# A third raw weight slot in the bidirectional scan, one shared table of resets, and rotary halves exchanged through a doubled store

### What does this kernel compute?

```python
P = _in_proj(h, lp['w_in'])                 # h @ w_in, groups q, k, v, f, cs, co, gate
q = P['q'].reshape(B, T, HA, 2, DH_A)
k = P['k'].reshape(B, T, HA, 2, DH_A)
# rotary: within each 32 features of a head, two halves of 16
x1, x2 = xr[..., 0, :], xr[..., 1, :]
jnp.stack([x1 * c - x2 * s, x2 * c + x1 * s], axis=-2)
# the scan, forward and backward in time
sk = jnp.einsum('dbhvk,dbhk->dbhv', s, kk_t)
s = s * w_t[..., None, :] - sk[..., None] * b_t[..., None, :] + v_t[..., None] * k_t[..., None, :]
y = jnp.einsum('dbhvk,dbhk->dbhv', s, r_t)
```

### What was edited?

The scan stage's ring of raw weights has three slots where it had two, and one more load is issued ahead (`load(2)` at the start, `load(s + 3)` in the loop); the ring of split weights keeps two. The table of resets for the cumulative sum has one direction where it had two: the backward scan reads the forward table in forward order beside its reversed data. The buffer of exchanged rows is `ada_row`, an existing tile that this stage doesn't use. For query and key slots the result is stored twice in DRAM, the second copy 144 rows behind the first, so that a strided read of both copies gives the exchanged halves in four transfers of 32 partitions where there were eight of 16.

```diff
-        proj_d = nc.dram_tensor("proj_d", [N_PROJ, P, TOK], F32).ap()
+        TWIN = P
+        pair_d = nc.dram_tensor("pair_d", [N_PROJ, TWIN + 16 + P, TOK], F32).ap()
+        proj_d = pair_d[:, 0:P, :]
...
-            reset = sb(s2, "reset", [P, 2, GCOL])
+            reset = sb(s2, "reset", [P, GCOL])
...
-            rings = weight_rings(s2, 2, 2)
+            rings = weight_rings(s2, 3, 2)
...
-            rs = sb(s2, "turn_swapped", [P, SEQ])
+            rs = ada_row
...
-            swap = [(16 * b, 16 * (b ^ 1)) for b in range(8)]
+            stores = [sum(2 if q in turned else 1 for q in range(s % 2, s + 1, 2)) for s in range(len(slots))]
+            swapped = lambda j: pair_d[j, 16:16 + 2 * TWIN].rearrange("(w u z) t -> u w z t", w=2, z=32)[:, :, 0:16, 0:SEQ]
...
                     load(1)
+                    load(2)
                     def fetch(s):
...
-                        sp.wait_ge(sem(f"stored{s % 2}"), 16 * (s // 2 + 1))
+                        sp.wait_ge(sem(f"stored{s % 2}"), 16 * stores[s])
...
-                        sp.dma_start(rr[:, :], src[:, 0:SEQ]).then_inc(sem("turn_in"), 16)
-                        for at_p, from_p in swap:
-                            sp.dma_start(rs[at_p:at_p + 16, :], src[from_p:from_p + 16, 0:SEQ]).then_inc(sem("swap_in"), 16)
+                        sp.dma_start(rr[:, :], proj_d[slots[s][0], :, 0:SEQ]).then_inc(sem("turn_in"), 16)
+                        for u in range(4):
+                            sp.dma_start(rs[32 * u:32 * u + 32, :], swapped(slots[s][0])[u]).then_inc(sem("swap_in"), 16)
...
-                        if s + 2 < len(slots):
-                            load(s + 2)
+                        if s + 3 < len(slots):
+                            load(s + 3)
...
                         sp.dma_start(proj_d[j, :, 0:w], res[:, s % 2, 0:w]).then_inc(sem(f"stored{s % 2}"), 16)
+                        if s in turned:
+                            sp.dma_start(pair_d[j, TWIN + 16:TWIN + 16 + P, 0:SEQ], res[:, s % 2, 0:SEQ]).then_inc(sem(f"stored{s % 2}"), 16)
...
-                        pool.tensor_copy(rings[1][:, s % 2, :, :], rings[0][:, s % 2, :, :]).then_inc(sem("w_hi"), 1)
+                        pool.tensor_copy(rings[1][:, s % 2, :, :], rings[0][:, s % 3, :, :]).then_inc(sem("w_hi"), 1)
...
-                                        act.wait_ge(sem(f"stored{s % 2}"), 16 * (s // 2))
+                                        act.wait_ge(sem(f"stored{s % 2}"), 16 * stores[s - 2])
...
-                        dve.tensor_tensor_scan(L[:, rev], reset[:, d, rev], sg[d][:, rev], 0.0, ALU.mult, ALU.add).then_inc(sem("sums"), 1)
+                        dve.tensor_tensor_scan(L[:, rev], reset[:, :], sg[d][:, rev], 0.0, ALU.mult, ALU.add).then_inc(sem("sums"), 1)
```

More of the change, by code:

```diff
@@ L770, in _ @@
                     load(1)
+                    load(2)
                     def fetch(s):
                         n = turned.index(s)
-                        src = proj_d[slots[s][0]]
-                        sp.wait_ge(sem(f"stored{s % 2}"), 16 * (s // 2 + 1))
+                        sp.wait_ge(sem(f"stored{s % 2}"), 16 * stores[s])
                         if n:
                             sp.wait_ge(sem("rot_out"), 16 * n)
-                        sp.dma_start(rr[:, :], src[:, 0:SEQ]).then_inc(sem("turn_in"), 16)
-                        for at_p, from_p in swap:
-                            sp.dma_start(rs[at_p:at_p + 16, :], src[from_p:from_p + 16, 0:SEQ]).then_inc(sem("swap_in"), 16)
+                        sp.dma_start(rr[:, :], proj_d[slots[s][0], :, 0:SEQ]).then_inc(sem("turn_in"), 16)
+                        for u in range(4):
+                            sp.dma_start(rs[32 * u:32 * u + 32, :], swapped(slots[s][0])[u]).then_inc(sem("swap_in"), 16)
                     def put_rotated(s):
@@ L818, in split @@
                     def split(s):
-                        pool.wait_ge(sem(f"w_in{s % 2}"), 16 * (s // 2 + 1))
-                        pool.tensor_copy(rings[1][:, s % 2, :, :], rings[0][:, s % 2, :, :]).then_inc(sem("w_hi"), 1)
+                        pool.wait_ge(sem(f"w_in{s % 3}"), 16 * (s // 3 + 1))
+                        pool.tensor_copy(rings[1][:, s % 2, :, :], rings[0][:, s % 3, :, :]).then_inc(sem("w_hi"), 1)
                         split_lo(pool, sem, rings, s)
@@ L827, in rotate @@
                         pool.tensor_tensor(rr[:, :], rr[:, :], rope[:, 0, :], ALU.mult).then_inc(sem("rcos"), 1)
-                        pool.wait_ge(sem("swap_in"), 16 * len(swap) * (n + 1))
+                        pool.wait_ge(sem("swap_in"), 64 * (n + 1))
                         pool.tensor_tensor(rs[:, :], rs[:, :], rope[:, 1, :], ALU.mult).then_inc(sem("rsin"), 1)
@@ L1163, in scaled @@
                             dve.tensor_tensor(R[d][:, :], R[d][:, :], L[:, :], ALU.mult).then_inc(sem("fm"), 1)
-                    dve.memset(reset[:, :, :], 1.0).then_inc(sem("one"), 1)
+                    dve.memset(reset[:, :], 1.0).then_inc(sem("one"), 1)
                     dve.wait_ge(sem("one"), 1)
-                    dve.memset(g8(reset[:, 0, :])[:, :, 0:1], 0.0).then_inc(sem("one"), 1)
-                    dve.memset(g8(reset[:, 1, :])[:, :, C - 1:C], 0.0).then_inc(sem("one"), 1)
-                    dve.wait_ge(sem("one"), 3)
+                    dve.memset(g8(reset[:, :])[:, :, 0:1], 0.0).then_inc(sem("one"), 1)
+                    dve.wait_ge(sem("one"), 2)
                     for d in range(2):
```

### Where does the old version spend its time?

One profiled execution on the slowest core, in us unless ns is written; L12 is line 12 of the kernel. 1 busy time (PEld: TensorE's weight loads), 2 busy tenths in 40 slices (PEclk: granted clock), 3 DMA queues, 4 the chain that ended last, 5 costly groups with the idle time before them and its releaser, 6 DMA issues. The chain is left out here.

```text
span 4121.7 us, 80895 instructions
## 1 busy us (share of the span) xinstructions
PE 3571.3 (87%) x36124; PEld 2659.2 (65%) x36124; DVE 1515.8 (37%) x2207; ACT 997.4 (24%) x1690; POOL 1047.9 (25%) x641
## 2 busy tenths in 40 slices
PE   5979989999787777999899597998889877679987
PEld 4658878888556553888644376877778554448843
DVE  3243434432676244311101524454442663342112
ACT  3312212221464120322100141222121552213200
POOL 2122233333014011322100322243444022224401
PEclk9989999999999889999999798999999999889998
DMA  6653344343214141122243143344443222413321
GB/s 243 205 156 101 105 127 119 91 122 100 93 51 150 69 138 40 57 67 62 94 147 133 51 160 121 94 116 117 132 130 105 100 92 93 163 41 97 87 102 41
DMA packets 454724, 444.30 MB, mean 108 GB/s; under 512 B 19876, under 2 KB 373338, under 8 KB 447466
## 3 DMA queue, kind: packets, MB, share of 16 engines
q1 hardware_dynamic: 452794, 430.35, 33.3%
q10 hardware_dynamic: 1584, 8.78, 0.6%
HBM read 350.32 MB, written 88.74 MB: 107 GB/s over the span
## 5 line engine op out<-in xcount | busy, mean ns | idle before, releaser
L855 PE MATMUL ps<-I-280_h_hi,I-1958_w_hi 128*128 128x256 f32 (+1 forms) x832 | 302.1, 363 | 32.5 <-POOL I-1959_w_lo L329 32.5
L855 PE MATMUL ps<-I-281_h_lo,I-1958_w_hi 128*128 128x256 f32 (+1 forms) x832 | 285.7, 343 | 4.0 <-issue 4.0
L855 PE MATMUL ps<-I-280_h_hi,I-1959_w_lo 128*128 128x256 f32 (+1 forms) x832 | 285.7, 343 | 0.0
L855 PE MATMUL ps<-I-22095_h_hi,I-23492_w_hi 128*128 128x512 f32 (+1 forms) x544 | 216.8, 398 | 32.5 <-POOL I-23493_w_lo L329 30.5
L2074 PE MATMUL ps<-I-21346_w_down,I-18202_hf 128*128 128x512 f32 x528 | 234.1, 600 | 9.1 <-DMA I-21346_w_down<-in_ffn_down 9.1
L855 PE MATMUL ps<-I-22095_h_hi,I-23493_w_lo 128*128 128x512 f32 (+1 forms) x544 | 203.6, 374 | 0.3 <-issue 0.3
L855 PE MATMUL ps<-I-22096_h_lo,I-23492_w_hi 128*128 128x512 f32 (+1 forms) x544 | 203.6, 374 | 0.0
L855 PEld LDWEIGHTS ps<-I-280_h_hi,I-1958_w_hi 128*128 128x128 f32 x832 | 159.3, 192 | 55.5 <-POOL I-1959_w_lo L329 33.7
L2074 PEld LDWEIGHTS ps<-I-21346_w_down,I-18202_hf 128*128 128x128 f32 x528 | 99.2, 191 | 143.3 <-issue 133.3
L338 PE MATMUL ps<-I-18203_h_hi,I-18207_w_hi 128*128 128x512 f32 x704 | 179.7, 336 | 1.1 <-DVE I-18204_h_lo L380 1.1
L338 PE MATMUL ps<-I-18204_h_lo,I-18207_w_hi 128*128 128x512 f32 x704 | 179.5, 336 | 0.0
(11 more groups left out here) (824 smaller groups left out, 8169.3 us busy)
## 6 DMA issues: line engine op xcount, KB each, us to landing
I-1957_w_raw<-in_w_in SPq DMA_DIRECT2D x52, 512.0 KB, 4.7
I-23491_w_raw<-in_w_in SPq DMA_DIRECT2D x52, 512.0 KB, 5.0
I-21350_ada_w<-in_ada_w SPq DMA_DIRECT2D x24, 1024.0 KB, 4.9
I-18206_w_raw<-in_ffn_up SPq DMA_DIRECT2D x44, 512.0 KB, 3.9
I-37126_w_raw<-in_ffn_up SPq DMA_DIRECT2D x44, 512.0 KB, 3.9
proj_d<-I-1960_result SPq DMA_DIRECT2D x52, 384.0 KB, 2.8
I-482_ada_w<-in_ada_w SPq DMA_DIRECT2D x16, 1024.0 KB, 5.7
I-21346_w_down<-in_ffn_down SPq DMA_DIRECT2D x22, 512.0 KB, 5.9
```

Of the source, the lines that this page charges most:

```text
L855: m = pe.matmul(bank(6 + i % 2, n_c), w[:, k, :], hv[:, k, c0:c0 + n_c], start=k == 0 and v == 0, stop=k == KT - 1 and v == 2)
```

### How long did it take before?

| | |
|---|---|
| median of 3 runs | 4132.44 us (4118.54 to 4132.5) |
| the profiled execution's own time | 4123.52 us |
| span of its profile | 4121.7 us |
| TensorE matmul busy | 3571.3 us (87%) |
| VectorE, ScalarE, GpSimd busy | 1515.8, 997.4, 1047.9 us |
| granted TensorE clock, mean | 0.942 |
| DMA moved | 444.30 MB |
| scan stage, layer 0 | about 250 to 1040 us |
| scan stage, layer 1 | about 2500 to 3205 us |

### What was predicted before the run?

TensorE was taken to bound the scan stage. Two thirds of 28.6 us of waits plus 5 us of clock gave 24 us off 4118 to 4132 us, about 4106 us; predicted 4107 us, between 4088 and 4130 us.

### What happened to the run time?

Change in run time: +0.64%.

The changed kernel is slower: 4156.29 us median (4150.8 to 4166.41, 6 runs) against 4132.47 us (4118.54 to 4136.84, 6 runs) of the kernel before, a ratio of 1.0064 with a 95% interval of 1.0048 to 1.008. Its profiled execution took 4150.8 us and has a span of 4148.8 us.

A forecast was written before the change was run, and what follows sets the result against it.

The forecast's parts named there:

- TensorE sets the pace: Scan stage: TensorE is busy 618.61 of 705 us in layer 1; 28.6 us of its idle time for split weights is within reach.
- The wait of 6.38 us near 603 us: Layer 0 scan: a third raw slot issues the weight load one slot earlier, ahead of the burst, so this TensorE wait goes.
- About two thirds of it comes back as time: Scan stages: 28.6 x 2/3 us of TensorE's waits for split weights are saved, plus perhaps 5 us of clock: 24 us.
- Four reads for eight: Exchange in rotated slots: saves about half of 3.68 us of issue per slot, less one more store; mostly off the path.
- The burst delays more than weights: SyncE queue at group changes: next group's sums come late too (ScalarE waited 4.73 us); about a third of 28.6 us returns as waits.
- The shared resets: Scan stage's reset table, one direction for two: costs nothing.
- The strongest way to the slow side: One queue: second store and earlier loads cost 3 us at some ten group changes, about 4160 us; slower by over 0.5%: 0.06.

### Why was the prediction wrong?

It forecast 4107 us, 24 us less than before by its sum, with a range of 4088 to 4130 us. Measured were 4156.29 us, 24 us more.

**The main cause of the outcome** is the form of the four exchanged reads. Each reads two runs of 16 rows, and the trace shows 0.13 of the 16 DMA engines busy, as much as two of them, while these reads end. With the same four reads, sizes and places, but over 32 neighbouring rows (halves not exchanged), the kernel took 4102.42 us: 54 us less. With four runs of 8 rows it took 4131.12 us, between the two. With eight reads of 16 rows and the second store kept it took 4120.13 us, and without the second store 4113.84 us. By the Trainium skill, page "DMA: Bandwidth & Descriptors", section "Why a DMA increments its semaphore by 16 and not by 1", the number of engines is the largest one up to 16 that divides the slowest dimension of both access patterns, and the lowest-numbered ones are taken. Worked out from that rule, it is 2 for the changed reads, 4 for the reads of four runs and 16 for the others. The steady share of 0.13 agrees with it for two, and one microsecond at 0.24 for four; which engines they are, no run here shows. All these variants read the first copy alone, where the changed kernel takes half of its rows from the second; that this matters is not excluded by a run of its own.

**Point by point.**

- *TensorE sets the pace, and of its 63.0 us of idle time for split weights 28.6 us, those behind the first two slots, can be given back.* Right in kind, and too high for the third slot by itself. With the third slot and the old eight reads the idle time was 21.7 and 25.1 us in the two layers; beyond the first wait of each stage (14.7 and 14.9 us) 17.2 us were left, where there had been 32.0 us (28.6 us plus the 3.37 us of the second slot). With reads over neighbouring rows as well, 10.3 us were left.
- *The wait of 6.38 us near 603 us should go.* Right, also in the changed kernel: results there were stored 11.3 us earlier than before. But two later waits of layer 0 grew from 2.89 and 4.18 us to 6.77 and 7.32 us.
- *About two thirds of it comes back as time, with the clock 24 us.* Too high for the slot alone: with the exchange of before it brought 15 us (4129.18 to 4113.84 us, ratio 0.9951, interval 0.9934 to 0.9968), shared resets and moved row buffer included. By the profiles all of it came in layer 0, whose scan was 17 us shorter; layer 1's, from which the forecast counted on half, was 3.5 us longer. With four well spread reads and the second store the kernel gained 27 us (4102.42 us), part of it by the exchange. In the changed kernel the slot brought almost nothing: on two slots with the new exchange the time was 4160.47 us, 4 us more, with intervals that overlap.
- *Four reads for eight save about half of the 3.68 us of issue; it is mostly off the path.* **This step failed.** There was a saving in issue, 2.49 us for 3.68 at that place, a third and not half. But the step priced a transfer by what it costs to issue and left out how long it takes to land. At the group of reads issued near 2742 us in layer 1, GpSimd had its exchanged rows 1.4 us after the last of the eight was issued, and 5.9 us after the last of the four. Its wait for the exchanged rows rose from 33.8 to 73.0 us in layer 1, and the transfers behind them suffered: the stores of 256 KB that follow took 6.6 us to land for 2.4. The queue waits for those stores before it loads the next group's inputs, so the inputs came later (VectorE's wait 28.0 us for 19.7), and with them the scan's chain. "Off the path" was wrong as well: with eight reads replaced by four spread ones, the second store in both, the kernel gained 18 us (4120.13 to 4102.42 us), so the exchange was on the path in both directions.
- *The burst delays more than weights, and about a third comes back as such waits.* Right in kind, and larger. At three changes of group in layer 1 TensorE's wait for ScalarE's copies was 1.70, 5.66 and 0.98 us before, and 5.97, 10.35 and 5.60 us after: 4.3 to 4.7 us more each, about as much as the stores in front of the group's inputs took longer to land (4.2 us). In total it rose from 10.7 to 21.9 us.
- *The shared resets cost nothing.* No run separates them; the kernel with resets, buffer and third slot was faster than before.
- *The strongest way to the slow side: second store and earlier loads delay inputs and results in the one queue, 3 us at each of ten changes of group, about 4160 us.* The size came out right with the wrong culprit, and that is luck. Inputs and results were delayed, but by the reads' form; the second store was worth about 6 us, and the earlier loads made no kernel slower. The cost wasn't even either: the new exchange on two slots cost 7 us in layer 0 and 24 us in layer 1.

In layer 1's scan, 30 us longer than before, TensorE was busy for 15 us more (633.8 us for 618.6, with the same 12324 matmuls) and idle for 15 us more. Of single waits, that for split weights grew by 9 us and that for ScalarE's copies by 11 us, and others shrank. The busy time grew mostly in the projections' matmuls, by 13 us for the same 1632. The granted clock of 2500 to 3205 us fell from 0.95 to 0.93 of the full 2.4 GHz in the same stretch, so the waits seem to have cost time twice. Layer 0's scan ended 7 us earlier than before in the same kernel because the slot's gain is there: it brought 17 us with the old exchange and 14 us with the new one, while the reads' form cost 13 us in layer 0 and 34 us in layer 1 (changed kernel against that with neighbouring rows, one profile each). Why layer 1 gained nothing from the slot stays open.

### What carries over to other kernels?

Fewer transfers of the same bytes need not be cheaper. Here a pattern with a 2 in its outermost place kept two of 16 DMA engines busy, and the stores queued behind it took 6.6 us to land for 2.4. Before a merge of transfers, write out the outermost count of both patterns and look at the DMA share while only they are under way; after it, compare the landing times of the unchanged transfers behind them. When a deeper buffer takes a wait away, look for the next thing in the same in-order program that can hold the work, here a rotation ahead of the split.

### What did the runs show of the hardware?

- While a share of 0.13 of the DMA engines was busy, two of 16, they moved 45 GB/s. The unchanged stores of 256 KB behind such reads (two runs of 16 rows) took 6.6 us to land, against 4.4 us behind reads of four runs of 8 rows, 3.0 us behind reads of one run of 32 rows, and 2.4 us behind eight reads of 16 rows.
- Issue time per transfer differed with the pattern. At their quickest, the eight reads of one run of 16 rows took 3.67 us to issue and the four reads of one run of 32 rows 1.82 us, 0.46 us each; the four reads of two runs took 2.49 us, 0.62 us each, and those of four runs 2.55 us, 0.64 us each. The eight reads varied much, from 3.67 to 5.60 us (4.4 us on average over 32 rotated slots before), the four of two runs little (2.49 to 2.67 us).
- The matmuls of the feed-forward stage between the two scans, whose code and data weren't touched, ran slower in the profiles of the changed kernels. From the first weight load of that stage to its last it was 350.4 us before (1641.4 to 1991.8) and 356.5 us after (1633.7 to 1990.2). From 1700 to 2000 us the granted clock was 1.00 in both. One of its three products had a mean of 344 ns for 336, the other two 338 ns. The kernel with the third slot alone shows it too (one product before, then two of this kernel, the latter for 1700 to 2000 us):

```profile
L338 PE MATMUL ps<-I-18203_h_hi,I-18208_w_lo 128*128 128x512 f32 x704 | 179.5, 336 | 0.0
```

```profile
L340 PE MATMUL ps<-I-18201_h_hi,I-18206_w_lo 128*128 128x512 f32 (+1 forms) x566 | 148.5, 344 | 0.0
L340 PE MATMUL ps<-I-18201_h_hi,I-18205_w_hi 128*128 128x512 f32 (+1 forms) x568 | 145.8, 338 | 0.0
```

  It took back some 6 us of layer 0's gain. What causes it wasn't tried; it doesn't separate the changed kernel from its faster variants, which have it as well.
